# The output product of the second block's mixer: last slab in its own buffer, three group norms by square root, part of the first block's token rows on VectorE

**Profiler page.** One profiled execution on the slowest core, in us unless ns is written; L12 is line 12 of the kernel. 1 busy time (PEld: TensorE's weight loads), 2 busy tenths in 40 slices (PEclk: granted clock), 3 DMA queues, 4 the chain that ended last, 5 costly groups with the idle time before them and its releaser, 6 DMA issues.

```text
span 3191.8 us, 36443 instructions
## 1 busy us (share of the span) xinstructions
PE 2980.7 (93%) x13636; PEld 1999.7 (63%) x13636; DVE 2076.0 (65%) x4774; ACT 642.7 (20%) x1608; POOL 613.7 (19%) x568
## 2 busy tenths in 40 slices
PE   8999999999999999999999888888989988888877
PEld 8958998895985899698685333333438643333322
DVE  7743523776774533377575877777756587777775
ACT  1113122110101223021153111111124421111110
POOL 0010000100001000100011334444421144444442
PEclk9999999999999999999999999999999999999999
DMA  6443223454454322455436999999994699999998
GB/s 232 172 167 132 104 83 140 162 185 158 172 185 145 132 83 103 145 188 210 157 131 269 421 419 418 414 415 419 418 387 148 229 421 420 419 413 417 408 421 356
DMA packets 116240, 831.53 MB, mean 261 GB/s; under 512 B 13024, under 2 KB 13280, under 8 KB 15840
## 3 DMA queue, kind: packets, MB, share of 16 engines
q0 software_dynamic: 73728, 536.90, 40.7%
q1 hardware_dynamic: 40752, 282.35, 24.6%
q10 hardware_dynamic: 1584, 9.96, 0.9%
HBM read 828.10 MB, written 1.05 MB: 260 GB/s over the span
## 4 chain that ended last, share of the span: by engine, by line
PE 63%; DMA 23%; DVE 8%; issue 5%; ACT 1%; POOL 0%; another core or an unknown queue 0%; POOLq 0%; DVEq 0%; SPq 0%; ACTq 0%
DMA arena<-table_uv,idx 23%; PE bank L473 12%; PE bank L535 8%; PE bank L2512 8%; PE bank L379 6%; PE bank L711 5%; PE bank L460 4%; PE bank L947 3%; PE bank L2199 2%; PE bank L406 2%; PE bank L2378 2%; DVE arena L3141 1%; DVE arena L2876 1%; DVE diag L3149 1%; PE bank L2234 1%
## 5 line engine op out<-in xcount | busy, mean ns | idle before, releaser
L2512 PE MATMUL bank<-arena,diag 128*128 128x512 f32 x2048 | 1012.2, 619 | 183.0 <-DVE diag L3149 175.9
L2512 PEld LDWEIGHTS bank<-arena,diag 128*128 128x128 f32 x2048 | 356.5, 191 | 716.3 <-DVE diag L3149 455.4
L3141 DVE CUSTOM_DVE_ANT_0 arena<-arena 128x1024 f32<-128x1024 f32 x512 | 625.7, 1222 | 252.9 <-DMA arena<-table_uv,idx 250.6
L3244 POOL DMA_INDIRECT arena<-table_uv,idx x512 | 534.3, 1044 | 910.8 <-PE bank L2512 707.3
L2754 ACT ACTIVATE dots<-dots 128x1 f32<-128x1 f32 x512 | 103.7, 203 | 1080.3 <-DVE dots L3141 1077.5
L1824 POOL TENSOR_TENSOR x_tok<-arena,ktail 128x1024 f32<-128x1024 f32 (+1 forms) x12 | 27.4, 2284 | 1513.7 <-ACT arena L976 1513.7
L460 PE MATMUL bank<-x,ring 128*128 128x128 f32 x1408 | 174.3, 278 | 13.3 <-DMA ring<-stream 13.3
L3149 DVE TENSOR_SCALAR diag<-cst,dots,soft 128x128 f32<-128x128 f32 x512 | 176.4, 344 | 2.3 <-issue 1.8
L460 PEld LDWEIGHTS bank<-x,ring 128*128 128x128 f32 x1408 | 167.1, 195 | 14.5 <-issue 8.9
L711 PE MATMUL bank<-x,ring 128*128 128x256 f32 x768 | 173.1, 379 | 0.0
L379 PE MATMUL bank<-x,ring 128*128 128x256 f32 x768 | 170.6, 384 | 0.0
(11 more groups left out here) (668 smaller groups left out, 4424.2 us busy)
## 6 DMA issues: line engine op xcount, KB each, us to landing
ring<-stream SPq DMA_DIRECT2D x251, 1024.0 KB, 4.8
arena<-table_uv,idx POOLq DMA_INDIRECT x512
ktail<-ln_rows ACTq DMA_DIRECT2D x6, 1024.0 KB, 4.8
arena<-mem_rows SPq DMA_DIRECT2D x2, 1024.0 KB, 10.4
cst<-stream SPq DMA_DIRECT2D x2, 1024.0 KB, 7.3
arena<-stream SPq DMA_DIRECT2D x2, 1024.0 KB, 9.3
sq<-keys ACTq DMA_DIRECT2D x2, 1024.0 KB, 4.8
cst<-consts SPq DMA_DIRECT2D x1, 1547.0 KB, 8.1
```

The source lines that it names most:

```text
L2512: last = mm(bank[4 + 2 * tt + half][:, :], diag[:, n % DIAGS, :], row_slot(n)[:, D + 512 * half:D + 512 * half + 512], start=(h == 0 and k ...
L3141: v.tensor_tensor_reduce(u, u, tok[:, tt, :], 1.0, 0.0, ALU.mult, ALU.add, dots[:, tt, k:k + 1]).then_inc(u_used.sem, 1)
L3244: g.indirect_dma_start(out=row_slot(n), out_offset=None, in_=peer_uv, in_offset=bass.IndirectOffsetOnAxis(ap=idx[:, h % 2, tt, k:k + 1], a ...
```

**Timings so far.**

| what | before |
|---|---|
| median of 3 runs | 3192.85 us |
| profiled execution's own time | 3193.65 us |
| its span | 3191.8 us |
| PE busy | 2980.7 us (93%) |
| DVE busy | 2076.0 us (65%) |
| ACT busy | 642.7 us (20%) |
| POOL busy | 613.7 us (19%) |
| gathers in DMA queue 0 | 73728 packets, 536.90 MB |
| share of the chain that ended last: PE, DMA, DVE | 63%, 23%, 8% |

**Computes.**

```python
def second_block(x, mem, ...):
    for l in range(DEPTH):
        ...
        cat = jnp.stack([y_pool, y_conv, y_diff, y_sc, y_mem], axis=2)
        cat = rmsnorm(cat, group_norm[l].reshape(N_GROUPS, GROUP_WIDTH)).reshape(b, s, MIX_WIDTH)
        x = x + cat @ w_out[l]
        x = x + peer_ffn(rmsnorm(x, norm_ffn[l]), peer_wq[l], peer_subkeys[l], peer_u[l], peer_v[l])

def peer_ffn(xn, wq, subkeys, u_tab, v_tab):
    q = (xn @ wq).reshape(b, s, PEER_HEADS, 2, PEER_HALF)
    sc = jnp.einsum('bshjc,hjkc->bshjk', q, subkeys).astype(jnp.float32)
    top_s, top_i = lax.top_k(sc, PEER_TOPK)
    ...                      # 16 experts of each token and head: idx, gate g
    act = jax.nn.gelu(jnp.einsum('ckd,cd->ck', u_tab[ic], xc), approximate=False)
    return jnp.einsum('ck,ckd->cd', (gc * act).astype(v_tab.dtype), v_tab[ic])

def layer_norm(x, g, b):     # first block: its result is also kept in token rows, x_tok
    ...
    return ((xf - mu) * lax.rsqrt(var + LN_EPS) * g + b)
```

**Change tried.** The fifth output slab no longer goes through the ring: it is loaded into `last_out`, a stretch of the arena free once the differential attention's outputs are computed, at its own place in the sequence of loads. The second tile's part of slab 0, all but one `part`, and of slab 1 move behind the end of the first tile's product; the sum of the second tile then ends on a signal of its own. The last three of the five group norms (memory, short convolution, convolution) take one `Sqrt` on ScalarE each and a `reciprocal` on VectorE, in place of `Ln` and `Exp` on ScalarE. The order of the gather slots is changed so that the overlaid ones still come last. In the first block the token rows of the second tile after the second norm (n = 1) are computed by VectorE in steps 4 and 5 of the second feed-forward, and no longer by GpSimd.

```diff
@@ -52,6 +52,7 @@
 MEM_STATS_AT, GB_AT = 4, 12
 EARLY_AFTER = (6, 7) + tuple(range(GU_SLABS + 3, GU_SLABS + 8))
 EARLY_IN_GU = 2
+ROWS_AT = (4, 5)
 SLABS = OUT_AT + OUT_SLABS + GU_SLABS + DOWN_SLABS
 K_AHEAD_AT = (OUT_AT + OUT_SLABS, SLABS + 1)
 K_AHEAD_BANK = 7
@@ -1400,6 +1401,8 @@
                         pair_sums(l, f, j // 4)
                     if l == 0 and f == 0:
                         memory_norm(j)
+                    if f == 1 and j in ROWS_AT:
+                        token_rows(l, ROWS_AT.index(j))
                 if last_stage(l, f):
                     one_pair_sums(l, f, 1)
                 for i in range(GU_SLABS + 2, W_SLABS):
@@ -1493,6 +1496,18 @@
                 step.join()
                 v.tensor_tensor(row, row, gb[:, 1, 0:HALF], ALU.add).then_inc(rows_by_dve, 1)
 
+            def token_rows(l, i):
+
+                row = x_tok[:, 1, :]
+                if i == 0:
+                    dve.wait_ge(gb_loaded.sem, gb_loaded.at(l, 32))
+                    dve.wait_ge(z_act.sem, z_act.at(l, 4))
+                    step.did(v.tensor_tensor(row, y[:, 1, :], gb[:, 0, :], ALU.mult))
+                else:
+                    dve.wait_ge(x_tok_ready.sem, x_tok_ready.at(l, 3))
+                    step.join()
+                    v.tensor_tensor(row, row, gb[:, 1, :], ALU.add).then_inc(x_tok_ready.sem, 1)
+
             def memory_norm(j):
                 if j == MEM_STATS_AT:
                     dve.wait_ge(mem_loaded, 32)
@@ -1815,7 +1830,7 @@
             for l in range(DEPTH):
                 for n in range(3):
                     pool.wait_ge(gb_loaded.sem, gb_loaded.at(l, 16 * (n + 1)))
-                    for tt in range(TT):
+                    for tt in range(1 if n == 1 else TT):
                         pool.wait_ge(z_dve.sem, z_dve.at(l, 2 * n + tt + 1))
                         pool.wait_ge(z_act.sem, z_act.at(l, 2 * n + tt + 1))
                         final = l == DEPTH - 1 and n == 2
@@ -1856,18 +1871,20 @@
 S_OUT = 12
 OUT2_BLOCKS = N_GROUPS * GT * KC
 OUT2_SLABS = OUT2_BLOCKS // BLOCKS
-S_WQ = S_OUT + OUT2_SLABS - 1
+LAST_OUT = OUT2_SLABS - 1
+S_WQ = S_OUT + LAST_OUT - 1
 SLABS2 = S_WQ + HELD_FROM
 QUERY0_SLAB = SLABS2
 HELD_SLAB = QUERY0_SLAB + 1 - HELD_FROM
-STREAM2 = HELD_SLAB + PEER_HEADS
+LAST_OUT_SLAB = HELD_SLAB + PEER_HEADS
+STREAM2 = LAST_OUT_SLAB + 1
 RING2 = 4
 MEM2_AT, MEM2_T_AT = 10, 12
 PER_HEAD = TT * TOPK
 GATHERS = PEER_HEADS * PER_HEAD
 SLOTS = 8
-SLOT_AT = (0, 1, 2, 3, 4, 6, 7, 5)
-CAT_SLOT, QUERY0_SLOT = 5, 7
+SLOT_AT = (0, 1, 2, 4, 6, 7, 3, 5)
+CAT_SLOT, QUERY0_SLOT = 4, 7
 DIAGS = 4
 
 
@@ -1975,6 +1992,7 @@
         rows = arena[:, 0:64 * T].rearrange("p (s d) -> p s d", d=2 * D)
         tok = arena[:, 64 * T:72 * T].rearrange("p (t d) -> p t d", d=D)
         gffn = flat_q[:, 12 * T:12 * T + D]
+        last_out = arena[:, 24 * T:32 * T]
         wq0 = arena[:, 40 * T:48 * T].rearrange("p (b n) -> p b n", n=P)
         dvz = sb("dvz", TT, DF_HEADS, P)
         mvz = sb("mvz", TT, MA_HEADS, P)
@@ -2077,7 +2095,8 @@
         cat_ms = sig("cat_ms", N_GROUPS)
         cat_std = sig("cat_std", N_GROUPS)
         cat_ready = sig("cat_ready", N_GROUPS)
-        out_done = sig("out_done", 3)
+        out_done = sig("out_done", 4)
+        last_out_loaded = sem("last_out_loaded")
         x_mixed = sig("x_mixed", 4)
         tok_ready = sig("tok_ready", 2)
         wq_copied = sig("wq_copied", PEER_HEADS)
@@ -2134,6 +2153,9 @@
                 if u == S_OUT:
                     sp.wait_ge(ds_biased.sem, ds_biased.at(l, 2 * DF_HEADS))
                     hold(l, 6)
+                if u == S_OUT + 2:
+                    sp.wait_ge(do_done.sem, do_done.at(l, 1))
+                    sp.dma_start(last_out, stream[l * STREAM2 + LAST_OUT_SLAB]).then_inc(last_out_loaded, 16)
                 if u == S_OUT + 3:
                     sp.wait_ge(pool_ready.sem, pool_ready.at(l, 1))
                     sp.wait_ge(poolw_done.sem, poolw_done.at(l, 1))
@@ -2374,7 +2396,7 @@
                 group_squares(1)
 
                 def part(s, r, tt, half):
-                    w = ring[:, (l * SLABS2 + S_OUT + s) % RING2].rearrange("p b n -> p (b n)")
+                    w = last_out if s == LAST_OUT else ring[:, (l * SLABS2 + S_OUT + s) % RING2].rearrange("p b n -> p (b n)")
                     return mm(bank[OUT_BANK[tt][half]][:, :], cat[:, 2 * OUT_ORDER[s] + r, tt * P:tt * P + P],
                               w[:, r * D + half * HALF:r * D + half * HALF + HALF],
                               start=(s == 0 and r == 0), stop=(s == N_GROUPS - 1 and r == 1))
@@ -2386,7 +2408,10 @@
                     return last
 
                 def out_ready(s):
-                    slab(l, S_OUT + s)
+                    if s == LAST_OUT:
+                        pe.wait_ge(last_out_loaded, 16 * (l + 1))
+                    else:
+                        slab(l, S_OUT + s)
                     pe.wait_ge(cat_ready.sem, cat_ready.at(l, s + 1))
 
                 for b in range(MIX_BANKS):
@@ -2408,7 +2433,7 @@
                 pe.wait_ge(cat_std.sem, cat_std.at(l, 2))
                 group_squares(3)
                 group_squares(4)
-                out_tile(0, 1).then_inc(slab_done.sem, 1)
+                part(0, 0, 1, 0)
                 for s in (2, 3):
                     out_ready(s)
                     out_tile(s, 0)
@@ -2459,18 +2484,22 @@
                     return last
 
 
-                part(1, 0, 1, 0)
+                part(0, 1, 1, 0)
                 to_channels(l, 1, 0)
-                part(1, 1, 1, 0)
-                part(1, 0, 1, 1)
+                part(0, 0, 1, 1)
+                part(0, 1, 1, 1).then_inc(slab_done.sem, 1)
                 pe.wait_ge(wq0_loaded, 16 * (l + 1))
                 xn_waits(l, 1, 0)
                 query_tile(bank[0], wq0, 0, range(QUERY_PIECES)).then_inc(q0_done.sem, 1)
-                part(1, 1, 1, 1).then_inc(slab_done.sem, 1)
+                part(1, 0, 1, 0)
                 pe.wait_ge(keys_loaded.sem, keys_loaded.at(l, 16))
                 pe.wait_ge(q0_copied.sem, q0_copied.at(l, 1))
                 pe.wait_ge(sc_read.sem, sc_read.at(l, 0))
                 key_scores(0, 0).then_inc(sc_done.sem, 1)
+                part(1, 1, 1, 0)
+                for r in range(2):
+                    last = part(1, r, 1, 1)
+                last.then_inc(slab_done.sem, 1)
                 out_tile(2, 1).then_inc(slab_done.sem, 1)
                 out_tile(3, 1).then_inc(slab_done.sem, 1)
                 for r in range(2):
@@ -2478,7 +2507,7 @@
                 last.then_inc(out_done.sem, 1)
                 for r in range(2):
                     last = part(4, r, 1, 1)
-                last.then_inc(slab_done.sem, 1)
+                last.then_inc(out_done.sem, 1)
                 w1 = slab(l, S_WQ + 1)
                 query_tile(bank[1], w1, 0, range(KC))
                 to_channels(l, 1, 1)
@@ -2714,9 +2743,10 @@
                 act.wait_ge(pw_done.sem, pw_done.at(l, 1))
                 fn(cat[:, 2:4, :].rearrange("p c t -> p (c t)"), bank[2][:, :], ACT.Copy)
                 group_square(G_CONV, bank[2][:, :])
-                group_logs(2, 3, 4)
-                step.join()
-                group_exps(2, 3, 4)
+                for n in (2, 3, 4):
+                    act.wait_ge(cat_ms.sem, cat_ms.at(l, n + 1))
+                    fn(group_root(OUT_ORDER[n]), bank[GROUP_BANK[OUT_ORDER[n]]][:, 0:T], ACT.Sqrt,
+                       bias=eps[:, 0:1]).then_inc(cat_std.sem, 1)
                 act.dma_start(subk, keys[l]).then_inc(keys_loaded.sem, 16)
 
                 def query0(tt):
@@ -2738,7 +2768,6 @@
                     fn(gate[:, h % 2, tt, :], best[:, tt, :], ACT.Exp, bias=gsum[:, h % 2, tt, 0:1],
                        accum_out=gsum[:, h % 2, tt, 1:2]).then_inc(gate_exp.sem, 1)
 
-                root_table()
                 sums(l, 1, 0)
                 by_channel(l, 1, 0)
                 query0(0).then_inc(q0_copied.sem, 1)
@@ -2942,6 +2971,9 @@
                 def group_scaled(n):
                     g = OUT_ORDER[n]
                     dve.wait_ge(cat_std.sem, cat_std.at(l, n + 1))
+                    if n > 1:
+                        step.did(v.reciprocal(group_root(g), group_root(g)))
+                        step.join()
                     for c in (GT * g, GT * g + 1):
                         last = stt(cat[:, c, :], cat[:, c, :], prm[:, M_GROUP + c:M_GROUP + c + 1], group_root(g), ALU.mult,
                                    ALU.mult)
@@ -2973,10 +3005,7 @@
                     group_scaled(n)
 
                 def mixed(tt, half):
-                    if tt + half < 2:
-                        dve.wait_ge(out_done.sem, out_done.at(l, 2 * tt + half + 1))
-                    else:
-                        dve.wait_ge(slab_done.sem, slab_done.at(l, S_OUT + OUT2_SLABS))
+                    dve.wait_ge(out_done.sem, out_done.at(l, 2 * tt + half + 1))
```

(7 more changed lines are left out.)

**Effect.** The edit hardly moved the run time (-0.22%).

The kernel after takes 3186.05 us (median of 12 runs, 3184.14 to 3187.75), the kernel before 3192.93 us (12 runs, 3191.58 to 3194.63). The ratio is 0.9978, with a 95% interval of 0.997 to 0.9985: 6.9 us less, clear of noise.

A forecast was written before the change was run, and what follows sets the result against it. TensorE was taken to bound the stretch between mixer and gathers, transfers the gather stage behind it. 3192.85 less 4.0 (2 us in each of two layers) less 0.2 for the token rows gave 3188.6 us, range 3184.5 to 3195.0 us.

The forecast's parts named there:

- two terms of the sum: Lead and freed bytes in two layers, 4.0 us, and the token rows, 0.2 us, both taken off 3192.85 us.
- The end of the first tile's product comes earlier by three parts: Between mixer and gathers: three second-tile parts come later, end up to 2.6 us earlier; 1.8 us of lead taken.
- seventeen parts up to that end: After the group squares TensorE runs 34 records, 17 parts of 512 columns, 14.7 us, before the first tile's product ends.
- a wait of 1.2 us: TensorE's wait for the third norm if its reciprocal takes 2 us, leaving 1.4 us of lead.
- An earlier first gather moves the whole stage: Transfer-bound gather stage, 2.5 us per 1 MB: it all starts earlier, unless the queue runs dry during the first rows.
- The fifth slab, loaded early: Head of the gather queue: up to 1 MB of weight loads leaves; with the lead at most 3 us a layer.
- The two thirds: Share counted of the at most 3 us a layer from lead and freed bytes: 2 us, 4 us in two layers.
- The token rows are worth 0, perhaps 0.3 us: Token rows leave GpSimd, 2.5 us a pass, for a VectorE with gaps while TensorE is busy: 0, perhaps 0.3 us gained.
- The strongest way to the other side: Reciprocals over 2 us: TensorE waits, second tile late, queue dry, feed-forward sums delayed; about 2 us more a layer, 3197 us.
- The chances: Whole kernel: faster by over 0.2% (under 3186.5 us) 0.2, within 0.2% 0.73, slower by over 0.2% 0.07.

**Why the prediction was right.**

The kernel after takes 6.9 us less than the kernel before (3186.05 and 3192.93 us); 4.2 us less, 3188.6 us, were forecast, with a range of 3184.5 to 3195.0 us. The direction and the range held; the size was short by 2.6 us, because two terms of the sum were too small. The main cause of the gain lies in the second block, between its mixer and its gathers: 5.3 us of the 6.9 us are what is left when the 1.6 us of the token rows are taken off, from the early load of the last output slab (2.3 us) and from the new order of the parts together with the square roots (3.0 us). The three shares, with 95% intervals from resampling the runs:

- The token rows taken off GpSimd: with them alone the kernel took 1.6 us less than before (0.8 to 2.5), and with them alone put back on GpSimd the kernel after took 1.5 us more (0.6 to 3.3). The two agree. Each is smaller than 2.9 us, the reach to either side of the wider 95% interval that was returned with each such kernel's ratio to before, so the share is less sure than the whole.
- The last output slab loaded early, into its own buffer, with the order of the gather slots that goes with it: added to the token rows it took another 2.3 us off (1.5 to 3.8), with the first gather no earlier.
- The new order of the parts together with the square roots: the remaining 3.0 us (1.4 to 4.4), from 3.9 us below before to 6.9 us below. Neither works well alone. With own buffer and token rows in place, the order without the roots took 2.1 us more than neither (1.0 to 3.9); the roots without the order took 1.0 us off when added to the token rows (an interval that holds zero) and 1.7 us when added to the token rows and the buffer (5.6 and 3.9 us below before, with intervals that overlap). With the roots in place the order was worth 1.3 us (0.4 to 3.4): putting the parts back where they were took the kernel after to 3187.3 us.

Point by point:

**The end of the first tile's product comes earlier by three parts, 2.6 us, less what TensorE waits for the third norm; 1.8 us of lead.** Right, and close: from the start of the last three group squares to the end of the product 16.6 us became 14.9 us, 1.7 us in each layer. (The prediction counted seventeen parts up to that end; the last of its 34 records, two, are a part of the second tile that follows it. The lead is the same.) TensorE now waits 0.78 us for the norm. At 2 us a reciprocal a wait of 1.2 us was forecast, but the prediction's own terms, 1688.9 us plus 2 us plus two scalings against 1690.9 us, give 0.8 us; the reciprocal takes 1.75 us. No row that the prediction named showed so wide a reciprocal, but the profile of the kernel before has reciprocals of 1,024 elements in the first block at 6.55 us, 6.4 ns an element, which gives 1.64 us for 256. That group in the kernel before and in the kernel after, and the new one (groups of instructions: count, busy us, mean ns of one, idle before):

```profile
L1608 DVE RECIPROCAL arena<-arena 128x1024 f32<-128x1024 f32 x2 | 13.1, 6552 | 21.2 <-ACT arena L1100 21.2
L1623 DVE RECIPROCAL arena<-arena 128x1024 f32<-128x1024 f32 x2 | 13.1, 6553 | 21.2 <-ACT arena L1101 21.2
L2975 DVE RECIPROCAL arena<-arena 128x256 f32<-128x256 f32 x6 | 10.5, 1748 | 17.9 <-ACT arena L2748 17.9
```

The Trainium skill, VectorE: DVE Perf Modes, in the section "First, the fixed hardware budget", says that a reciprocal is an iterated division with a repeat count of 8; by that rule it costs several times a plain pass, and the trace agrees, with 1.75 us beside 0.44 us, half of what two scalings of the same width take.

**An earlier first gather moves the whole stage.** Right in one layer of two, by one trace each. In the second layer, the last gather of the kernel after comes 2.1 us earlier than in the kernel before with only the own buffer and the token rows (669.4 and 671.4 us from the squares), for a lead of 1.7 us. In the first layer it comes 0.1 us earlier (678.8 and 678.9 us) for the same lead: this is the step that failed. The likely reason stands in the timeline of SyncE's queue of the kernel after:

```profile
1718.60 0.33 SPq L2121 DMA_DIRECT2D ring<-stream  x1
```

The second tile's parts were moved back, so the ring slots come free later, and the first layer's last slab is issued 1.5 us behind the first gather (1717.09 us) and not 1.1 us ahead of it, as with the old order. 1 MB, 2.5 us at 420 GB/s, is back in the head of the queue, where it had been before the slab got its own buffer. In the second layer, which loads one slab less, the last one is issued 1.8 us ahead of the first gather. The traces of all eight kernels bear this out: from the first gather of layer 1 to the last it is 645.5 and 645.8 us in the two where the last slab is issued ahead of the first gather, and 647.2 to 648.1 us in the six where it is issued behind it. That this is what takes the first layer's lead was not tried by itself. The Trainium skill, DMA: Bandwidth & Descriptors, in the section "Queues, rings and completion order", has each DMA engine take turns between the queue rows packet by packet; by that rule a slab issued behind a gather shares the engines with it at once rather than after it. The trace agrees: in the kernel after that slab lands 9.2 us after its issue, the one issued 1.9 us ahead of the gather 4.9 us after its own.

**The fifth slab, loaded early, takes up to 1 MB out of the queue's head; with the lead this is worth at most 3 us a layer, of which two thirds are counted.** The size was short, and the split between the layers was not seen: 4 us were counted for both layers, and the runs leave 5.3 us (6.9 less 1.6 for the token rows; taken straight from the times of the two kernels, 4.8 us, 3.8 to 6.1). The early load is 2.3 us of it. The two thirds were a judgement, and that the sum came within 1.3 us of the runs is in part luck.

**The token rows are worth 0, perhaps 0.3 us.** For its size this term was missed by most: 0.2 us went into the sum and 1.6 us were measured. The prediction asked whether VectorE had room for the two passes, and it had. It did not ask what GpSimd's passes did at the place they left. There they stretched VectorE's two-input passes from 0.7 to 2.8 us. In the first layer that cost TensorE nothing (its records across the passes take 13.7 us before, and 13.8 us with only the token rows moved to VectorE). In the second TensorE also ran at 1.2 GHz, the lower of its two levels, for a few microseconds after a wait for a slab (granted clock 0.87 and 0.78 in the two windows of 5 us from 1350 us before, 1.00 in both after). The same 24 matmul and transpose records behind that wait took 4.77 us before (3.18 and 1.59) and 3.09 us after (2.05 and 1.04), 1.7 us less. From the end of that wait to the second block's last group squares it is 334.3 us before and 333.8 us with the rows put back on GpSimd, and 331.9 to 332.1 us in the six traces with them on VectorE: about 2 us, the size of what the runs measured. The clock was down there in both traces with the rows on GpSimd and in none of the six with them on VectorE. Whether the rows bring it down is open. TensorE's wait for the slab was 3.01 and 2.82 us in the two traces with the dip, 2.50 to 2.79 us in four without and 1.3 us in the other two; whether so small a difference decides, or whether the two dips fell there by chance, the runs don't tell. Chance is a rival: at about 250 us, where no trace shows a wait, the clock falls in six of the eight traces and in two not, and at about 1,022 us it falls in all but the one with the rows put back on GpSimd; that trace reached the squares 0.8 us ahead of the kernel after in spite of the dip at 1,351 us. The mean granted clock of the timed runs does not settle it either: 0.9940 over the 54 runs of before, 0.9945 with the rows alone on VectorE, 0.9948 in the kernel after and 0.9947 with the rows put back, where 1.7 us lost would be 0.0005. What is shown of the token rows is their time; how they cost it is not. The Trainium skill, TensorE: Matmul & The Clock Gate, in its Part 1 under "What's actually happening", says that the clock follows how busy TensorE has lately been; that this dip stands directly behind a wait agrees with it. The dips near 250 us stand behind no wait but behind 32 records of matmuls eight columns wide.

**The strongest way to the other side: reciprocals of over 2 us make TensorE wait and the second tile come late, 3197 us.** It did not come about with the square roots, whose reciprocals took 1.75 us. The kernel after with logarithm and exponential in their place showed its shape: TensorE waited 2.44 us a layer, the second tile's first row was multiplied 2.6 us later than with the old order, and the kernel took 5.1 us more than the kernel after. Even so it stayed 1.8 us below before.

The chances, 0.2 for faster by over 0.2%, 0.73 for within it, leaned to the smaller change, and the measured 0.22% fell on the side with 0.2. It lies close to that bound, and its interval, 0.15 to 0.3%, covers both sides.

**What to carry to other kernels.**

When a load is moved out of a ring, look at every later load of the ring: here each moved up by one slot, and 1 MB less stood before and among the first gathers of a stage bound by transfers. That paid 2.3 us without any engine being faster. When work is moved back to shorten one path, ask which buffers it frees later and whose loads then come in front of the stage that was to start sooner. And before work is moved between VectorE and GpSimd, look at what the engine it leaves does to the other at that place, and at TensorE's granted clock there, as well as whether the new engine has room. A difference between two traces ahead of the place that was changed is not its effect: here the same point came up to 2.7 us earlier or later in traces of like kernels, so a stretch is measured from a mark just before it, and over several traces.

**What the runs showed of the hardware.**

- A reciprocal on VectorE takes 6.4 to 6.8 ns an element of a row (1.75 us for 256, 6.55 us for 1,024), four times a scaling of 256, of which two take 0.88 us. ScalarE's square root of the same 256 took 0.47 us. With logarithm and exponential the first of three norms waits for all three logarithms and for a table load of 1.28 us; with a square root it can be worked on at once, which was worth 1.7 us of TensorE's wait here (2.44 and 0.78 us). The second and third then follow at the pace of VectorE, 2.6 us a norm.
- A two-input VectorE pass of 0.68 us took 2.83 us while a GpSimd pass of 2.88 us ran beside it.
- The gather stage moves 420 to 423 GB/s in most stretches of 40 us, but 391 to 419 GB/s in nearly every second one from the fifth on, in all five kernels in which this was looked at. What makes these dips is open. They differ by up to 20 GB/s between kernels in the same place; over 40 us that is an estimated 1.9 us (20 of 420 GB/s), so they blur shifts of the stage by a microsecond.
- A slab of 1 MB landed 4.9 us after its issue when it was issued 1.9 us ahead of the stage's first gather, and 9.2 us after it when it was issued 1.5 us behind.
- TensorE's granted clock fell to 1.2 GHz after waits of 3.01 and 2.82 us and not after waits of 2.50 to 2.79 us in like traces; at about 250 us it fell in six of eight traces without any wait, behind 32 records of matmuls eight columns wide.
